# Two projection slabs of each layer's mixer as seven block products instead of eight

## The edit

The 512 x 1024 weights and the 1024 x 256 tokens are each cut 2 x 2, and the product is made from seven block products and their sums (`mix_step`: one to seven), where the plain form has eight. For each layer:

- GpSimd makes four sums of tokens, 128 x 512 each (`mix_tokens`), and for each of the two slabs four sums of weights, 128 x 1024 each (`mix_weights`), one of them in place in the ring's slot. Those of `cqf` stand ahead of all its other work of the mixer, those of `az` behind the masks of the inverse.
- TensorE makes seven products of 8 matmuls with 128 moving columns, where it made 32 matmuls with 256 columns for a slab. Each slab takes three banks (A, B, D) where it took two. Bank A is copied out between products that go on adding to it.
- For `cqf` four products stand where `cf` stood, and three where `cq` stood. For `az` products one, two, six and five stand in n = 1, seven between `hs` and the wait for `u` in n = 2, four and three behind `dS` in n = 2.
- ScalarE makes four copies of 128 x 256 a slab and applies the functions at the end; VectorE makes three additions of 128 x 256 a slab (`mix_add`). The third of `az` stands in n = 3 between the update of `u` and the level scores. VectorE's step on `cf` (the lower bound, `kc`) moves behind both `soften`.
- SP's wait before loading out 0 and up 0 is for the slab's seventh product. Semaphore counts of the FFN are moved along.

```diff
+        MIX_HELD = ("one", "six", "five", "seven")
+        MIX_ORDER = {"cqf": ("one", "two", "six", "five", "seven", "three", "four"),
+                     "az": ("one", "two", "six", "five", "seven", "four", "three")}
+        of_thousand = lambda v: v.rearrange("p (k c) -> p k c", k=4)
+        spare_cols = shared[:, XC.at:XC.at + 1024]
+        assert XC.at + 1024 <= room
+        mix_sums = {"cqf": [of_thousand(v) for v in (shared[:, 4096:5120], shared[:, 5120:6144], spare_cols)],
+                    "az": [cs[:, 4:8, :], cs[:, 8:12, :], of_thousand(spare_cols)]}
+        mix_rows = [v.rearrange("p (k c) -> p k c", k=4) for v in
+                    (A3.view[:, 20736:21248], A3.view[:, 21248:21760], A3.view[:, 18944:19456])] + [first_sum]
+        mix_fifth = A3.view[:, 21760:22016].rearrange("p (i c) -> p i c", i=2)
+
+        def mix_place(unit, v, t):
+
+            if unit == "cqf":
+                return (cf if v else cq)[:, :, th(t)]
+            return sz[:, 2 * v:2 * v + 2, th(t)]
...
+                def mix_step(unit, step):
+
+                    raw = lambda v, k: slab3(unit)[:, 4 * k:4 * k + 4, T * v:T * (v + 1)]
+                    rows = lambda k, t: hT[:, 4 * k:4 * k + 4, th(t)]
+                    if step in ("one", "two", "five"):
+                        ph3.hold(pe, ({"one": "A", "two": "B", "five": "D"}[step], unit))
+                    bank = {"two": "B", "five": "D", "three": "D"}.get(step, "A")
+                    if step == "one":
+                        w4, b4 = raw(0, 0), rows(0, 0)
+                    elif step == "two":
+                        w4, b4 = raw(0, 1), rows(1, 0)
+                    elif step == "five":
+                        pe.wait_ge(S("tokens_summed"), due("tokens_summed", 4))
+                        pe.wait_ge(S("weights_summed"), mix_sum(unit, 2))
+                        w4, b4 = raw(1, 0), mix_rows[0]
+                    elif step == "six":
+                        pe.wait_ge(S("tokens_summed"), due("tokens_summed", 4))
+                        pe.wait_ge(S("weights_summed"), mix_sum(unit, 3))
+                        pe.wait_ge(S("held_copied"), mix_held(unit, "one"))
+                        w4, b4 = mix_sums[unit][1], mix_rows[1]
+                    elif step == "seven":
+                        pe.wait_ge(S("held_copied"), mix_held(unit, "six"))
+                        w4, b4 = mix_sums[unit][0], mix_rows[2]
+                    elif step == "three":
+                        pe.wait_ge(S("weights_summed"), mix_sum(unit, 4))
+                        pe.wait_ge(S("held_copied"), mix_held(unit, "five"))
+                        w4, b4 = mix_sums[unit][2], rows(1, 1)
+                    else:
+                        pe.wait_ge(S("held_copied"), mix_held(unit, "seven"))
+                        w4, b4 = raw(1, 1), mix_rows[3]
+                    for i in range(2):
+                        for k in range(4):
+                            last = mm(PS[:, ph3.place((bank, unit)), th(i)], w4[:, k, th(i)], b4[:, k, :],
+                                      start=(step in ("one", "two", "five") and i == 0 and k == 0),
+                                      stop=(step in ("two", "three", "four") and i == 1 and k == 3), skip_group_check=True)
+                    last.then_inc(S("sum_products"), 1)
+
                 if l == 0:
                     b = ph3.bank(pe, "x2_sums")
...
-                pair_of(w, ("cf", 0), 256)
+                for step in MIX_ORDER["cqf"][0:4]:
+                    mix_step("cqf", step)
                 for g in range(2):
                     pe.wait_ge(S("B_ready"), due("B_ready", g + 1))
                     tiles(ph3, ("Z", 0, g), blocks(lambda i, t, r_, n: (lambda k: BT[0][r_, 2 * g + i, t, :],
                                                                         lambda k: C("chunk_ident")[r_, :])), 1)
-                pair_of(w, ("cq", 0), 0)
-                last_unit3[where3[("cqf", 0)]] = ("cq", 0)
+                for step in MIX_ORDER["cqf"][4:7]:
+                    mix_step("cqf", step)
                 w = slab3("cig")
                 tiles(ph3, "ci", [(slice(t * HG, (t + 1) * HG), *by_tok(w, 0, HG, t)) for t in range(TT)], KT)
...
                                         last.then_inc(psum_full, 1)
+                        if n == 2:
+                            mix_step("az", "seven")
                         ph3.freed(pe, ("wS", n))
                     if 0 < n < NCH - 1:
                         tiles(ph3, ("dS", n), [(slice(i * P, (i + 1) * P), lambda k, i=i: kd[r_, t, i, :],
                                                 lambda k, i=i: u[r_, t, i, :]) for i in range(DNH)], 1)
-                        filler(n)
+                        for step in MIX_ORDER["az"][0:4] if n == 1 else MIX_ORDER["az"][5:7]:
+                            mix_step("az", step)
                     if n == 0:
                         pe.wait_ge(S("qk_levels"), due("qk_levels", 2))
...
                             ph3.read(sp, last_unit3[before])
+                        elif SL3[before][0] in MIXED:
+                            sp.wait_ge(S("sum_products"), mix_at(SL3[before][0], MIX_ORDER[SL3[before][0]][6]))
                         elif SL3[before][0] == "up":
                             n = SL3[before][1] - FIRST_SUMMED + 1
...
+                def mix_copy(unit, step):
+
+                    bank, dst = {"one": ("A", mix_place(unit, 0, 0)), "six": ("A", mix_place(unit, 0, 1)),
+                                 "five": ("D", mix_fifth), "seven": ("A", mix_place(unit, 1, 1))}[step]
+                    act.wait_ge(S("sum_products"), mix_at(unit, step))
+                    if (unit, step) == ("az", "five"):
+                        act.wait_ge(S("fourth_read"), mix_added("cqf", 2))
+                    A(dst, pair_of_tiles(ph3.place((bank, unit))), ACT.Copy).then_inc(S("held_copied"), 1)
+
+                def mix_last(unit, fn):
+
+                    act.wait_ge(S("sum_products"), mix_at(unit, "four"))
+                    b = ph3.place(("A", unit))
+                    A(mix_place(unit, 1, 0), pair_of_tiles(b), fn).then_inc(psum_free[b], 1)
+                    act.wait_ge(S("fourth_read"), mix_added(unit, 2))
+                    return A(mix_place(unit, 1, 1), mix_place(unit, 1, 1), fn)
+
+                mix_copy("cqf", "one")
                 act.wait_ge(S("conv_ready"), due("conv_ready", 3))
                 A(cs[:, 8:12, :], cs[:, 8:12, :], ACT.Silu).then_inc(S("qkv_steps"), 1)
-                evac(("cf", 0), cf, ACT.Sigmoid)
+                for step in MIX_HELD[1:]:
+                    mix_copy("cqf", step)
+                mix_last("cqf", ACT.Sigmoid).then_inc(S("qkv_steps"), 1)
+                act.wait_ge(S("fourth_read"), mix_added("cqf", 3))
+                A(cq, cq, ACT.Silu)
...
+                for step in MIX_HELD[0:3]:
+                    mix_copy("az", step)
                 b = ph3.read(act, "hkt")
                 A(kdt, PS[:, b, :].rearrange("p (t n) -> p t n", t=TT), ACT.Copy).then_inc(psum_free[b], 1)
-                evac(("az", 1), sz[:, 2:4, :], ACT.Silu)
+                mix_copy("az", "seven")
+                mix_last("az", ACT.Silu)
+                act.wait_ge(S("fourth_read"), mix_added("az", 3))
+                A(sz[:, 0:2, :], sz[:, 0:2, :], ACT.Silu)
...
+                def mix_add(unit, n):
+
+                    bank, step, held_step, v, t = {1: ("B", "two", "one", 0, 0), 2: (None, None, "seven", 1, 1),
+                                                   3: ("D", "three", "six", 0, 1)}[n]
+                    place = mix_place(unit, v, t)
+                    dve.wait_ge(S("held_copied"), mix_held(unit, held_step))
+                    if bank:
+                        dve.wait_ge(S("sum_products"), mix_at(unit, step))
+                        b = ph3.place((bank, unit))
+                        V.tensor_tensor(place, place, pair_of_tiles(b), ALU.add).then_inc(psum_free[b], 1)
+                        ph3.freed(dve, (bank, unit))
+                        dve.sem_inc(S("fourth_read"), 1)
+                    else:
+                        V.tensor_tensor(place, place, mix_fifth, ALU.add).then_inc(S("fourth_read"), 1)
+
                 for g in range(2):
                     b = ph3.read(dve, ("qk", g))
                     V.tensor_tensor(z4(QK, g), PS[:, b, 0:4 * CH], z4(DT, g), ALU.mult).then_inc(psum_free[b], 1)
...
-                ph3.freed(dve, ("cf", 0))
+                mix_add("cqf", 1)
+                for g in range(2):
+                    b = ph3.read(dve, ("Z", 0, g))
+                    V.tensor_tensor(f4(XI[:, 2 * g:2 * g + 2]), ident4, PS[:, b, 0:4 * CH].rearrange("p (q c) -> p q c", q=4),
...
+                                    ALU.mult).then_inc(S("p_ready"), 1)
+                soften(0)
+                for n in (2, 3):
+                    mix_add("cqf", n)
+                soften(1)
+                dve.wait_ge(S("qkv_steps"), due("qkv_steps", 4))
```

(56 more changed lines are left out.)

43 lines of the change are left out of this document (14 added, 29 removed).

## What the kernel has to compute

```
for l in range(2):
    h = rmsnorm(x, g_mix_pre[l])                      # 256 x 1024
    (a_q, a_k, a_v, a_z, a_b, a_a, b_q, ..., c_q, c_f, c_i, c_g) = split(h @ w_in[l])
    o_a = gated_deltanet(a_q, a_k, a_v, a_z, ...)     # a_z: 512 wide output gate, silu(a_z)
    o_b = dsa_attention(b_q, b_k, ...)
    o_c = hgrn2(c_q, c_f, c_i, c_g, ...)              # silu(c_q), sigmoid(c_f), 256 wide each
    x = x + rmsnorm(concat(o_a, o_b, o_c) @ w_out[l], g_mix_post[l])
    x = x + rmsnorm(conv_geglu_ffn(rmsnorm(x), ...), g_ffn_post[l])
```

## The kernel as it stood

| | us |
|---|---|
| median of 3 runs | 1642.68 |
| lowest and highest run | 1641.41, 1643.58 |
| profiled execution, span from first to last instruction | 1640.5 |
| median less that span | 2.2 |
| TensorE busy | 1563.5 (95%) |
| VectorE, ScalarE, GpSimd busy | 823.9, 354.9, 125.2 |
| mixer of layer 0, from aq to the scan's end, about | 830 to 960 |
| mixer of layer 1, the same, about | 1247 to 1377 |

### Its profile

The page is one execution under the profiler, slowest core; times in us unless marked ns, Lnnn a source line. Parts: engine busy times, 40 slices in busy tenths (PEclk is TensorE's granted clock), DMA queues, the critical chain, the costliest instruction groups (busy, mean ns, idle before and its releaser), DMA issues.

```text
span 1640.5 us, 28961 instructions
## 1 busy us (share of the span) xinstructions
PE 1563.5 (95%) x12356; PEld 1252.0 (76%) x12356; DVE 823.9 (50%) x1518; ACT 354.9 (22%) x636; POOL 125.2 (8%) x188
## 2 busy tenths in 40 slices
PE   6999999999999987788899999999999999999998
PEld 4448889965454544344788889999999888999998
DVE  2748678641111100000287636877556944487854
ACT  3125221131010000000234322232022542223311
POOL 0300000023000000000101101100200110010020
PEclk9999999999999998799999999999999999999999
DMA  9844255979999999999643113544444213345550
GB/s 364 305 158 152 105 207 204 365 310 409 426 426 426 429 424 425 429 420 413 211 168 137 57 53 124 184 155 158 179 122 154 103 53 104 104 155 165 188 188 26
DMA packets 126575, 376.80 MB, mean 230 GB/s; under 512 B 15386, under 2 KB 64898, under 8 KB 111232
## 3 DMA queue, kind: packets, MB, share of 16 engines
q1 hardware_dynamic: 125076, 374.23, 59.8%
q0 software_dynamic: 1216, 0.89, 0.2%
q10 hardware_dynamic: 172, 0.05, 0.0%
HBM read 374.10 MB, written 1.05 MB: 229 GB/s over the span
## 4 chain that ended last, share of the span: by engine, by line
PE 84%; DMA 9%; DVE 4%; ACT 2%; issue 1%; SPq 0%; DVEq 0%; ACTq 0%
PE PS L732 19%; PE PS L1794 14%; DMA ring<-in_moe_w_dram 8%; PE PS L1228 7%; PE PS L1872 6%; PE PS L1759 3%; PE PS L1257 3%; PE PS L1734 3%; PE PS L909 3%; PE PS L1889 2%; PE PS L1325 2%; PE PS L1174 2%; PE PS L852 2%; PE PS L1181 2%; PE PS L884 2%; PE PS L1417 2%
## 5 line engine op out<-in xcount | busy, mean ns | idle before, releaser
L732 PE MATMUL PS<-arena,ring 128*128 128x256 f32 x1088 | 240.5, 381 | 0.5 <-ACT arena L2276 0.5
L732 PEld LDWEIGHTS PS<-arena,ring 128*128 128x128 f32 x1088 | 204.9, 190 | 33.3 <-issue 3.8
L1794 PE MATMUL PS<-arena,ring 128*128 128x128 f32 x2016 | 226.1, 275 | 0.0
L1794 PEld LDWEIGHTS PS<-arena,ring 128*128 128x128 f32 x2016 | 225.6, 192 | 0.0
L3734 DVE TENSOR_TENSOR ring<-ring 128x1024 f32<-128x1024 f32 x104 | 129.0, 1261 | 3.0 <-DMA ring<-in_ffn_w_down_dram 1.0
L1872 PE MATMUL PS<-arena,ring 128*128 128x128 f32 x896 | 101.0, 275 | 0.0
L1872 PEld LDWEIGHTS PS<-arena,ring 128*128 128x128 f32 x896 | 100.5, 192 | 0.0
L3290 DVE COPY arena<-PS 128x512 f32<-128x512 f32 (+1 forms) x16 | 11.0, 690 | 140.5 <-PE PS L1325 90.1
L1325 PE MATMUL PS<-ring,arena 128*32 128x512 f32 x256 | 39.9, 777 | 37.3 <-DMA ring<-in_moe_w_dram 36.7
L3759 DVE SCALAR_TENSOR_TENSOR arena<-arena,colsL 128x255 f32<-128x255 f32 (+1 forms) x144 | 69.3, 522 | 1.9
L732 PE MATMUL PS<-arena 64*64 64x64 f32 (+5 forms) x1208 | 58.0, 233 | 2.5 <-DVE arena L3626 1.2
(11 more groups left out here) (563 smaller groups left out, 2366.5 us busy)
## 6 DMA issues: line engine op xcount, KB each, us to landing
ring<-in_moe_w_dram SPq DMA_DIRECT2D x58, 2048.0 KB, 17.6
arena<-in_moe_w_dram SPq DMA_DIRECT2D x24, 2048.0 KB, 18.4
ring<-in_w_in_dram SPq DMA_DIRECT2D x22, 2048.0 KB, 8.7
ring<-in_ffn_w_up_dram SPq DMA_DIRECT2D x44, 1024.0 KB, 7.2
ring<-in_ffn_w_down_dram SPq DMA_DIRECT2D x10, 2048.0 KB, 7.9
ring<-in_moe_w_dram SPq DMA_DIRECT2D x12, 1024.0 KB, 9.4
ring<-in_w_mod_dram SPq DMA_DIRECT2D x16, 512.0 KB, 12.3
ring<-in_w_mod_dram SPq DMA_DIRECT2D x8, 1024.0 KB, 9.7
```

Source lines behind the costliest of these rows:

```text
L732: last = mm(PS[:, b, place] if not isinstance(place, tuple) else PS[place[0], b, place[1]], lhsT(k), rhs(k), start=(k == 0), stop=(k == K ...
L1794: last = mm(PS[:, b, th(i)], w4[:, k, th(i)], b4[:, k, :], start=(first and i == 0 and k == 0), stop=(end and i == 1 and k == 3), skip_gro ...
```

## Measured

The kernel needs nearly the same time, 0.26% more.

| | before | after |
|---|---|---|
| median of 20 runs each | 1642.95 us (1637.52 to 1646.48) | 1645.65 us (1641.47 to 1660.75) |
| span of the profiled execution | 1640.5 us | 1642.8 us |
| ratio, 95% interval | | 1.0026 (1.0014 to 1.0039) |

The change costs 2.7 us by the medians. That is 0.16% by them and 0.26% by the ratio. The runs after reach higher: three of the 20, at 1652.7 to 1660.8 us, lie above all 20 before, and the means are 0.24% apart. The interval of the ratio lies above 1 and holds the bound of 0.2%. The forecast of 1645.8 is met within 0.2 us, and the question is whether the six terms behind it are.

A forecast was written before the change was run, and what follows sets the result against it. TensorE was taken as the bound, busy 95% of the span, with VectorE nearly one. -6.35 - 0.86 + 3.2 + 2.3 + 3.3 + 1.5 = +3.1 us, median 1642.7 to 1645.8 us; range 1640.0 to 1648.6.

The forecast's parts named there:

- products: TensorE's four slabs: 112 short matmuls replace 64 each, 12.56 us instead of 14.15; -6.35 us in all.
- wait filled in n = 2: Product seven fills TensorE's wait for VectorE's update of `u`, 0.24 and 0.62 us; -0.86 us.
- `av` 1's bank: Product two of `cqf` waits for the bank `av` 1 frees late, 1.72 and 1.47 us; +3.2 us.
- last level score: In n = 3 `hs` waits for bank D, freed by VectorE's third addition; 1.15 us a layer, +2.3 us.
- `az` sums beside L3572: In layer 0 GpSimd's `az` weight sums and VectorE's L3572 pairs alternate, making u0 late; +3.3 us.
- L3468 in layer 1: VectorE's L3468 is held up by GpSimd's fourth `cqf` sum; bounds nothing to 1.5 us, taken as +1.5.
- The two bank waits: TensorE's waits before product two for the bank of `av` 1: 1.72 us and 1.47 us, together 3.2.
- the arithmetic comes through: Rival: banks in time, n = 3 addition hidden; 1635.5 us without locks, 1640.3 with; chance 0.13.
- they don't hold each other up: Rival: VectorE and GpSimd don't delay each other, so 3.3 and 1.5 fall away; 1641.0 us, chance 0.17.
- dear short matmuls: Rival: short matmuls above 0.126 us each take the saving away; 1656 us or so, chance 0.03.
- The tie in layer 0: L3468 starts 0.07 us ahead of GpSimd's fourth `cqf` sum: nothing taken; +1.5 us if GpSimd wins.
- sums hurt more: Rival: GpSimd wins layer 0's tie (+1.5), or runs slower and meets layer 1's scans (+1); 1647.3 to 1648.5, chance 0.2.

The follow-up runs named there:

- e5: Changed kernel with bank skipped, third `az` addition ahead of `u`'s update, final norm's scale ahead of `vt`, fourth `cqf` sum after L3565; 1637.03 us, ratio 0.9969.
- e3: Changed kernel with layer 0's eight final-norm scale instructions (L3572/L3688) moved ahead of the multiplication of `vt` by beta; 1644.17 us, ratio 1.0008.
- e8: Changed kernel without GpSimd's 24 sums, products reading plain weights and tokens (other numbers result), bank waits kept; 1644.32 us, ratio 1.001.
- e4: Changed kernel with GpSimd's fourth sum of `cqf` waiting until VectorE's L3565 is done; 1643.34 us, ratio 1.0004.
- e1: Changed kernel with one PSUM bank skipped ahead of product two of `cqf`, so it doesn't take `av` 1's; 1645.24 us, ratio 1.002.
- e2: Changed kernel with VectorE's third addition of `az` issued ahead of the update of `u` in n = 3; 1646.19 us, ratio 1.0012.
- e6: Control: kernel before the change, with the final norm's scale moved ahead of `vt`; 1643.31 us, ratio 1.0009.
- e7: Changed kernel with both the skipped bank and the final norm's scale ahead of `vt`; 1641.58 us, ratio 0.9998.
- e9: Changed kernel unedited, run once more for its profile; 1641.28 us.
- e10: Changed kernel unedited, run a second further time for its profile; 1647.32 us.

## Looking back

### Why the prediction was right, and where not

Each term, in us for both layers, measured from start to start against the kernel before, so that the gap that opens around a wait is in it:

| step | forecast | measured | from |
|---|---|---|---|
| products | -6.35 | -4.82 | e5 |
| wait filled in n = 2 | -0.86 | -1.00 | 0.31 and 0.69; waits of 0.24 and 0.62 gone |
| `av` 1's bank | +3.2 | +3.68 | 1.97 and 1.71 over e5; waits of 1.71 and 1.44 |
| last level score | +2.3 | +2.18 | twice 1.09 |
| `az` sums beside L3572 | +3.3 | +1.88 | e3, e8 |
| L3468 in layer 1 | +1.5 | +1.36 | e4, e8 |
| sum | +3.1 | +3.28 (the stretches themselves: +3.28) | |

**The two bank waits** were right in place, releaser and length (forecast 1.72 and 1.47, measured 1.71 and 1.44); the products started again behind them cost 0.3 a layer more than the wait. They come from reading the order in which banks are taken, and the row of the last reader of each; the rival that the arithmetic comes through falls with e1, e2 and e8.

**The hold-up beside GpSimd** is shown by e3, e4 and e8 with e6 as control: only with the sums beside them are these VectorE instructions long. The rival that they don't hold each other up falls. But its price was 1.87, not 3.3, and three parts of the step were wrong. Counted from the start of the sums (forecast 914.3, measured 915.01), the pair of level 4 should have ended 10.65 us on and ended 10.11: GpSimd's sums start 2.42, 2.49 and 2.51 apart, so they lost 0.12 in all against those of layer 1 and not 0.48 to each half of a pair. Here it is VectorE that waits, and GpSimd hardly. From that end to the end of the last update are 0.67 us and not 0.95. And the forecast put u0 0.6 us behind the update's end, where it starts 0.10 behind it, as it did before (922.96 to 923.06): 0.5 us of plain error.

**L3468 in layer 1** had no row before. It takes 1.81 us instead of 0.43, and it isn't slowed to a share of its speed: it ends 0.28 after the sum beside it. The price taken by the nearest form (1.5) was within 0.14 of the 1.36 that came through. The Trainium skill, "SBUF — State Buffer", section "Who interferes with whom", says this of VectorE's fast mode; the rows of after agree, as in e2 (2.59) and e7 (2.58).

**The products** were the other term mis-sized. The pitch of a long row of short matmuls was taken for each product, but in the mixers they stand in groups of 16 to 64 between other work. Four in a row take 7.24 us in e5, 1.81 each, but those from 946.02 on take 1.88 to 1.98 from start to start, not 1.79; a slab is 12.71 or 13.00 and not 12.56, and the old slab was 14.01 to 14.11 and not 14.15.

The two errors are of opposite sign, +1.5 and -1.4 us, and cancel; what is left of them and of the other terms is smaller than the interval of the measurement. That the sum came within 0.2 us of the median is therefore in part luck; that each wait stood where it was named, with its releaser, is not. The kernel is slower, the way that was forecast. Whether by more than 0.2% isn't settled: the ratio says 0.26%, with 0.2% in its interval, the medians 0.16% and the stretches 0.20%. The prediction gave 0.42 to more. One number of its rivals is wrong in itself: for dear short matmuls it adds 11 us to the forecast and has 1656, where the 6.35 us of gain should first have been taken out, which gives 1663.

**The tie in layer 0** (rival "sums hurt more") was won in the changed kernel's first profile, nearly: L3565 took 0.63. It was lost in e2 and e7 and won with 0.43 in e1, e3, e9 and e10. Its price was 1.22 us in e2 and 1.51 in e7, against 1.5 forecast. The edits of e2 and e7 stand behind this point of the program, so which way it goes seems to change from one execution to another; but the unedited changed kernel won it in all three of its profiles, so that this is a part of the spread of its run times is not shown.

### What to carry to other kernels

Before arithmetic is traded for more intermediate results, write down the order in which the banks are taken and, for each bank that moves in the turn, the end of its last reader: here one more bank cost 5.9 us, more than the 4.8 that the products gave, and one skipped bank and one addition moved ahead took them back. Work that is "free" on GpSimd can cost what stands beside it on VectorE: look for instructions of VectorE with all operands in SBUF in the stretch of the sums, and move those or the sum. The updates that read PSUM kept their 0.42 us beside the same sums. Four edits of order made the difference between 0.26% slower and 0.31% faster, with the arithmetic the same.

### What the runs showed that was not expected

**A wait that costs the clock, in some executions.** Behind a wait of TensorE of 2.44 us the granted clock fell to 0.50 for some 3 us in e1 and e2, though TensorE was busy again from the first moment, and this cost 1.6 us, two thirds of the wait over again. In e4 and in three profiles of the changed kernel the wait was as long (2.39 to 2.44) and the clock stayed at 1.00. What decides it is open: the wait's length doesn't, nor do the instructions ahead of it, which are the same in e2 and the changed kernel. The Trainium skill, "TensorE: Matmul & The Clock Gate", section "Part 1: The HAM clock gate (the "warmup" mystery)", says that the look at TensorE's activity runs freely and isn't tied to the kernel's start; that would let one wait be met in one execution and missed in the next. No run here tests it. A profiled gain behind which a long wait remains should be read with the granted clock of the stretch behind that wait.

**The hold-up falls mostly on the one that comes second.** Where VectorE came upon a sum that was running it ended 0.28 us past the sum's end (L3565 in layer 1, e2 and e7, the last L3688), and that sum took 2.35 to 2.41 us, alone 2.35. Where L3565 came first, by 0.07 to 0.12 us in e1, e3, e9 and e10, it kept its 0.43 and the fourth sum took 2.53 to 2.57; in the first profile of the changed kernel, where it came 0.42 ahead, it took 0.63 and the sum 2.42. In a row of sums VectorE lost far more: 2.8 and 2.2 us a pair of L3688, the sums 0.12 in all. Shorter GpSimd instructions lose too: 1.72 us for L4116 in e1, whose form takes 1.26 in the changed kernel, where the one ahead of it, beside the end of VectorE's masks, takes 1.59.
